# Attention scores as two float32r matmuls of stacked high and low parts

## The diff under test

Queries and keys are split into a float32r high part and the rest. The 64 rows that held zeros now hold data: keys are stacked as high over low, queries as high twice and low twice, and two float32r matmuls in place of a float32 one make the scores. The mask is added by a float32r matmul. ScalarE makes the high parts, GpSimd the low ones (VectorE for the window's keys), and transfers within SBUF bring them to the other half of the partitions. In the order of the engines, exponentials run two jobs ahead instead of three, and the division comes one job later, ahead of the copy.

```diff
+def fox_high(nc, act, t, p, par):
+    c = p + 6
+    if par == 0:
+        nc.scalar.activation(t.qkvT[:, c], t.qkvT[:, c], ACT.Copy, scale=SCALE).then_inc(t.f_scaled, 1)
+        act.wait_ge(t.f_scaled, p + 1)
+    nc.scalar.activation(t.qh[0][par][half(par)], t.qkvT[half(par), c], ACT.Copy).then_inc(t.f_hi, 1)
+    nc.scalar.activation(t.kk[par][half(par)], t.qkvT[half(par), p + 10], ACT.Copy).then_inc(t.f_hi, 1)
+def fox_low(nc, pool, t, p, par):
+    pool.wait_ge(t.f_hi, p * 4 + (2 * par + 1))
+    nc.gpsimd.tensor_tensor(t.ql[0][par][half(par)], t.qkvT[half(par), p + 6],
+                            t.qh[0][par][half(par)].bitcast(F32), ALU.subtract).then_inc(t.f_lo, 1)
+    pool.wait_ge(t.f_hi, p * 4 + (2 * par + 2))
+    key = t.qkvT[half(par), p + 10]
+    nc.gpsimd.tensor_tensor(key.bitcast(F32R), key, t.kk[par][half(par)].bitcast(F32), ALU.subtract) \
+        .then_inc(t.f_lo, 1)
+def fox_pair(sp, t, p, par):
+    sp.wait_ge(t.f_hi, p * 4 + (2 * par + 1))
+    sp.dma_start(t.qh[0][par][half(1 - par)].bitcast(F32), t.qh[0][par][half(par)].bitcast(F32)).then_inc(t.f_landed[par], 16)
+    sp.wait_ge(t.f_lo, p * 4 + (2 * par + 1))
+    sp.dma_start(t.ql[0][par][half(1 - par)].bitcast(F32), t.ql[0][par][half(par)].bitcast(F32)).then_inc(t.f_landed[par], 16)
+    sp.wait_ge(t.f_lo, p * 4 + (2 * par + 2))
+    sp.dma_start(t.kk[par][half(1 - par)].bitcast(F32), t.qkvT[half(par), p + 10]).then_inc(t.f_landed[par], 16)
...
 # values stage
+            fox_pair(sp, t, 0, 0)
             sp.wait_ge(fv, 4)
...
+            fox_pair(sp, t, 0, 1)
+            for g in range(2):
+                sp.wait_ge(k_lo, g + 1)
+                sp.dma_start(t.k_pair[half(1 - g), g].bitcast(F32), t.qkvT[half(g), 4]).then_inc(k_landed, 16)
...
+            fox_high(nc, act, t, 0, 0)
             act.wait_ge(fv, 1)
...
+            act.wait_ge(turned, 4)
+            fox_high(nc, act, t, 0, 1)
...
             for par in range(2):
-                nc.gpsimd.memset(t.q_st[(1 - par) * HD:(2 - par) * HD, :, par], 0.0).then_inc(t.q_zero, 1)
-            pool.wait_ge(t.q_zero, 2)
-            nc.gpsimd.tensor_copy(t.k_st[:, 0], t.qkvT[:, 10]).then_inc(t.k_fox, 1)
+                fox_low(nc, pool, t, 0, par)
...
 # attention, score
-                    mm = nc.tensor.matmul(flat[:, o:o + x], q_st[:, br, par, n * P:(n + 1) * P],
-                                          k_st[:, br, k0 + h:k0 + h + x], start=True, stop=not diag)
+                    k = t.k_pair[:, i // 2, k0 + h:k0 + h + x] if br else t.kk[par][:, k0 + h:k0 + h + x]
+                    nc.tensor.matmul(flat[:, o:o + x], t.qh[br][par][:, n * P:(n + 1) * P], k, start=True, stop=False)
+                    mm = nc.tensor.matmul(flat[:, o:o + x], t.ql[br][par][:, n * P:(n + 1) * P], k,
+                                          start=False, stop=not diag)
                     if diag:
-                        mm = nc.tensor.matmul(flat[:, o + x - P:o + x], t.ident[:], t.mask[:],
+                        mm = nc.tensor.matmul(flat[:, o + x - P:o + x], t.ident_r[:], t.mask_r[:],
                                               start=False, stop=True)
...
 # ScalarE
-                    run(i, last, j, (exp, AHEAD_S), (copy, 1))
+                    run(i, last, j, (exp, AHEAD_E), (copy, 1))
                     if j == 0:
                         after(act, scored, i * NJ)
-                        stage(1, i, q_win)
+                        stage_window(i)
                     if j == FOX and not last:
                         after(act, scored, i * NJ + FOX)
-                        stage(0, i + 7, q_fox)
+                        for par in range(2):
+                            fox_high(nc, act, t, i + 1, par)
...
 # VectorE
-                    run(i, last, j, (maximum, AHEAD_S), (denominator, 0), (negate, AHEAD_S), (invert, 0),
-                        (copy, 1), (divide, 0))
+                    run(i, last, j, (maximum, AHEAD_S), (denominator, 0), (negate, AHEAD_S), (invert, 0))
+                    if j:
+                        divide(i, j - 1)
+                    run(i, last, j, (copy, 1))
+                divide(i, NJ - 1)
```

More of the change, by code:

```diff
@@ L547, in _, with half @@
                 mm.then_inc(summed, 1)
+def half(par):
+    return slice(par * HD, (par + 1) * HD)
+def fox_high(nc, act, t, p, par):
+    c = p + 6
+    if par == 0:
+        if not isinstance(p, int):
+            hold(act, t)
+        nc.scalar.activation(t.qkvT[:, c], t.qkvT[:, c], ACT.Copy, scale=SCALE).then_inc(t.f_scaled, 1)
+        act.wait_ge(t.f_scaled, p + 1)
+    if not isinstance(p, int):
+        hold(act, t)
+    nc.scalar.activation(t.qh[0][par][half(par)], t.qkvT[half(par), c], ACT.Copy).then_inc(t.f_hi, 1)
+    nc.scalar.activation(t.kk[par][half(par)], t.qkvT[half(par), p + 10], ACT.Copy).then_inc(t.f_hi, 1)
+def fox_low(nc, pool, t, p, par):
+    pool.wait_ge(t.f_hi, p * 4 + (2 * par + 1))
+    if not isinstance(p, int):
+        hold(pool, t)
+    nc.gpsimd.tensor_tensor(t.ql[0][par][half(par)], t.qkvT[half(par), p + 6],
+                            t.qh[0][par][half(par)].bitcast(F32), ALU.subtract).then_inc(t.f_lo, 1)
+    pool.wait_ge(t.f_hi, p * 4 + (2 * par + 2))
+    if not isinstance(p, int):
+        hold(pool, t)
+    key = t.qkvT[half(par), p + 10]
[8 more added lines that the diff above has]
+    sp.dma_start(t.kk[par][half(1 - par)].bitcast(F32), t.qkvT[half(par), p + 10]).then_inc(t.f_landed[par], 16)
 def values(nc, m, t, a):
@@ L563, in values @@
     negf_out = m.sem("v_negF_out")
-    first_q = [t.q_st[par * HD:(par + 1) * HD, 0, par] for par in range(2)]
+    k_hi = m.sem("v_window_key_high")
+    k_lo = m.sem("v_window_key_low")
+    k_landed = m.sem("v_window_key_landed")
+    consts = m.sem("v_consts")
     vchunks = [5, 14, 15, 16, 17]
@@ L580, in _ @@
                     .then_inc(t.negf_in[par], 16)
-            sp.wait_ge(bands, 16 * 5)
+            fox_pair(sp, t, 0, 1)
+            for g in range(2):
+                sp.wait_ge(k_lo, g + 1)
+                sp.dma_start(t.k_pair[half(1 - g), g].bitcast(F32), t.qkvT[half(g), 4]).then_inc(k_landed, 16)
+            sp.wait_ge(bands, 16)
+            sp.wait_ge(k_landed, 32)
         @block.tensor
@@ L603, in _ @@
             nc.scalar.activation(fe[:], fe[:], ACT.Ln, bias=1.0).then_inc(fx, 1)
[L604 to L607, removed]
+            act.wait_ge(turned, 4)
+            fox_high(nc, act, t, 0, 1)
+            for g in range(2):
+                nc.scalar.activation(t.k_pair[half(g), g], t.qkvT[half(g), 4], ACT.Copy).then_inc(k_hi, 1)
+            nc.scalar.activation(t.ident_r[:], t.ident[:], ACT.Copy).then_inc(consts, 1)
+            nc.scalar.activation(t.mask_r[:], t.mask[:], ACT.Copy).then_inc(consts, 1)
         @block.gpsimd
@@ L611, in _ @@
             nc.gpsimd.memset(one[:], 1.0).then_inc(fo, 1)
-            pool.wait_ge(turned, 2 * len(vchunks))
+            pool.wait_ge(fo, 1)
             for par in range(2):
-                nc.gpsimd.memset(t.q_st[(1 - par) * HD:(2 - par) * HD, :, par], 0.0).then_inc(t.q_zero, 1)
-            pool.wait_ge(t.q_zero, 2)
-            nc.gpsimd.tensor_copy(t.k_st[:, 0], t.qkvT[:, 10]).then_inc(t.k_fox, 1)
+                fox_low(nc, pool, t, 0, par)
         @block.vector
@@ L640, in _ @@
                                           m.psum[:, 2 + u % 4].rearrange("p (i c) -> p i c", c=P)).then_inc(copied, 1)
+            for g in range(2):
+                dve.wait_ge(k_hi, g + 1)
+                key = t.qkvT[half(g), 4]
+                nc.vector.tensor_tensor(key.bitcast(F32R), key, t.k_pair[half(g), g].bitcast(F32), ALU.subtract) \
+                    .then_inc(k_lo, 1)
             dve.wait_ge(sinks, 16)
@@ L660, in attention @@
     AHEAD_S = 3
-    q_st, k_st, nf = t.q_st, t.k_st, t.nf
+    AHEAD_E = 2
+    nf = t.nf
     scs = [m.at(f"at_scores{x}", [P, S], kb) for x, kb in enumerate((184, 188, 11, 203.75))]
@@ L673, in attention @@
     flat = m.psum[:].rearrange("p b n -> p (b n)")
-    q_zero, q_fox, k_fox, negf_in = t.q_zero, t.q_fox, t.k_fox, t.negf_in
-    q_win = m.sem("at_staged_q_window")
-    k_win = m.sem("at_staged_k_window")
+    negf_in = t.negf_in
+    w_scaled = m.sem("at_window_scaled")
+    w_hi = m.sem("at_window_high")
+    w_lo = m.sem("at_window_low")
+    w_landed = [m.sem(f"at_window_pair_landed{i}") for i in range(2)]
     b_win = m.sem("at_staged_band")
@@ L742, in load, with window @@
                 sp.dma_start(nf[:, par], row.partition_broadcast(P)).then_inc(negf_in[par], 16)
+            def window(i):
+                for par in range(2):
+                    sp.wait_ge(w_hi, i * 2 + (par + 1))
+                    sp.dma_start(t.qh[1][par][half(1 - par)].bitcast(F32), t.qh[1][par][half(par)].bitcast(F32))                         .then_inc(w_landed[par], 16)
+                    sp.wait_ge(w_lo, i * 2 + (par + 1))
```

(63 more changed lines are left out.)

## The program it belongs to

```python
# windowed attention (8 query heads, 2 key heads), keys of this block and the one before
logits = jnp.einsum('bnqhgd,bnkhd->bnhgqk', q, kb) * (HEAD_DIM ** -0.5)
logits = jnp.where(valid, logits + bias, NEG)
p = softmax(concatenate([logits, sink]))[..., :-1]
o = jnp.einsum('bnhgqk,bnkhd->bnqhgd', p, vb)
# forgetting attention (8 heads), all keys up to the query
s = jnp.einsum('bqhd,bkhd->bhqk', qi, k) * (HEAD_DIM ** -0.5)
s = s + Fi[..., :, None] - F[:, :, None, :]
s = jnp.where(kpos <= qpos, s, NEG)
p = softmax(s);  o = jnp.einsum('bhqk,bkhd->bqhd', p, v)
```

## The kernel as it stood

| | before |
|---|---|
| time, median of 3 | 3577.2 us |
| time of the profiled execution | 3577.78 us |
| its span in the trace | 3576.0 us |
| TensorE busy (share of the span) | 3332.3 us (93%) |
| VectorE busy | 2558.7 us (72%) |
| ScalarE busy | 1194.1 us (33%) |
| GpSimd busy | 1856.5 us (52%) |
| first and last exponential of attention (start) | 489.4 and 776.3 us |

### One profiled run, no edit

How to read it: one execution, slowest core, us unless ns; L and a number is a source line. 1 busy time by engine, 2 the same in 40 slices (tenths; PEclk the granted TensorE clock), 3 DMA queues, 4 the chain that set the end, 5 groups by cost and what they waited for, 6 DMA issues and landing times.

```text
span 3576.0 us, 49451 instructions
## 1 busy us (share of the span) xinstructions
PE 3332.3 (93%) x17307; PEld 2838.3 (79%) x17307; DVE 2558.7 (72%) x4990; ACT 1194.1 (33%) x2314; POOL 1856.5 (52%) x1087
## 2 busy tenths in 40 slices
PE   4999988888979997999999979999999999999997
PEld 3888766777868887888888868888888888888885
DVE  4111046653259998988988788888888888888888
ACT  3112135541132223666666522222222222222222
POOL 2991000003124434333333377777777877877876
PEclk8999989999999999999999989999999999999998
DMA  5443210013222212666666688888888888888886
GB/s 192 130 127 104 82 48 13 12 54 107 117 84 81 85 67 98 220 224 243 227 214 238 225 285 263 272 265 267 262 268 273 263 268 259 278 263 260 273 263 208
DMA packets 406217, 668.76 MB, mean 187 GB/s; under 512 B 217888, under 2 KB 269160, under 8 KB 403312
## 3 DMA queue, kind: packets, MB, share of 16 engines
q1 hardware_dynamic: 325040, 371.35, 32.3%
q0 software_dynamic: 78656, 286.30, 24.5%
q10 hardware_dynamic: 2304, 8.39, 0.6%
HBM read 567.35 MB, written 97.55 MB: 186 GB/s over the span
## 4 chain that ended last, share of the span: by engine, by line
PE 44%; DVE 10%; DMA 4%; ACT 1%; POOL 1%; issue 0%; SPq 0%; DVEq 0%; ACTq 0%; POOLq 0%
PE psum L2142 10%; PE psum L2143 10%; PE psum L2144 10%; PE psum L366 4%; PE psum L365 4%; PE psum L364 4%; DMA g_row<-in_expert_down,rows_of 4%; DVE g_hot L1838 3%; DVE g_hot L1817 2%; DVE g_hot L1821 2%; DVE g_row L1828 2%; PE psum L1298 1%; POOL ga_downT_lo L1290 1%; PE psum L1299 1%; PE psum L1300 1%; PE psum L1779 1%
## 5 line engine op out<-in xcount | busy, mean ns | idle before, releaser
L2142 PE MATMUL psum<-e_u_hi,e_w_hi 128*128 128x512 f32 x1536 | 600.3, 391 | 22.0 <-POOL e_w_lo L2366 16.0
L2143 PE MATMUL psum<-e_u_lo,e_w_hi 128*128 128x512 f32 x1536 | 599.7, 390 | 0.0
L2144 PE MATMUL psum<-e_u_hi,e_w_lo 128*128 128x512 f32 x1536 | 598.9, 390 | 0.0
L2248 DVE SCALAR_TENSOR_TENSOR acc<-e_row,e_row_weights,acc 128x1024 f32<-128x1024 f32 x256 | 478.1, 1868 | 19.9 <-DMA e_row<-in_expert_up,rows_of 12.0
L2232 DVE TENSOR_TENSOR acc<-acc,psum 128x512 f32<-128x512 f32 x508 | 337.7, 681 | 164.4 <-PE psum L2144 163.4
L2373 POOL TENSOR_TENSOR e_u_lo<-e_up,e_u_hi 128x1024 fp32r<-128x1024 f32 x128 | 387.2, 3025 | 53.3 <-ACT e_u_hi L2172 52.8
L2360 POOL DMA_INDIRECT e_row<-in_expert_up,rows_of x256 | 330.1, 1290 | 64.6 <-issue 53.4
L2142 PEld LDWEIGHTS psum<-e_u_hi,e_w_hi 128*128 128x128 f32 x1536 | 289.6, 189 | 81.4 <-POOL e_w_lo L2366 16.2
L2172 ACT ACTIVATE e_u_hi<-e_up 128x1024 fp32r<-128x1024 f32 x128 | 135.9, 1062 | 643.8 <-DMA e_up<-in_expert_up 419.6
L2144 PEld LDWEIGHTS psum<-e_u_hi,e_w_lo 128*128 128x128 f32 x1536 | 289.3, 188 | 60.7
L2143 PEld LDWEIGHTS psum<-e_u_lo,e_w_hi 128*128 128x128 f32 x1536 | 289.5, 188 | 58.3
(11 more groups left out here) (281 smaller groups left out, 8024.5 us busy)
## 6 DMA issues: line engine op xcount, KB each, us to landing
e_up<-in_expert_up SPq DMA_DIRECT2D x128, 512.0 KB, 5.8
gate_table<-g_table SPq DMA_DIRECT2D x12, 4096.0 KB, 13.3
e_table<-gate_table SPq DMA_DIRECT2D x128, 384.0 KB, 7.2
e_left<-gelus_ahead SPq DMA_DIRECT2D x76, 384.0 KB, 7.1
e_left<-in_expert_downT SPq DMA_DIRECT2D x51, 512.0 KB, 4.7
ga_downT<-in_expert_downT SPq DMA_DIRECT2D x49, 512.0 KB, 4.2
gelus_ahead<-ga_gelu SPq DMA_DIRECT2D x48, 384.0 KB, 2.6
pw_raw<-in_w_in SPq DMA_DIRECT2D x34, 512.0 KB, 3.8
```

The costliest lines, as they stand in the source:

```text
L2142: nc.tensor.matmul(to, W_hi[:, q, rows], U_hi[:, q, cols], start=c == mine[0], stop=False)
L2143: nc.tensor.matmul(to, W_hi[:, q, rows], U_lo[:, q, cols], start=False, stop=False)
L2144: mm = nc.tensor.matmul(to, W_lo[:, q, rows], U_hi[:, q, cols], start=False, stop=c == mine[-1])
L2248: nc.vector.scalar_tensor_tensor(out=mine, in0=ring[r][:], scalar=weights[:, k:k + 1], in1=mine, op0=ALU.mult, op1=ALU.add).then_inc(r_use ...
```

## Measured

Run time stayed within half a per cent, down by 0.36%.

The changed kernel takes 3563.14 us (median of 8 runs, 3557.91 to 3571.54) against 3576.84 us for the kernel before in the same comparison. The ratio is 0.9964, with a 95% interval from 0.9953 to 0.9974: 13.7 us faster, a third of the 42 us forecast, and outside the range of 3518 to 3555 us.

A forecast was written before the change was run, and what follows sets the result against it. TensorE was taken to bound the forgetting half, latencies and order the window half. Four pairs at 9.4 + 2.5 - 1 us, less 2 us of preparation, gave 42 us less: 3535 us, range 3518 to 3555.

The forecast's parts named there:

- The forgetting half is bound by TensorE, and cheaper scores shorten it: Forgetting half: TensorE sets the pace; scores give 7.6 us less, masks 1.8, all on the path: 9.4 us a pair.
- the sum: Whole kernel: 4 x (9.4 + 2.5 - 1) - 2 = 42 us less, giving 3535 us.
- The new order frees the window half: 2.5 us: Window half: exponential and division no longer stand ahead of awaited work; 2.5 us back of 24.
- Subtractions and transfers fit beside the halves: Both halves: subtractions of about 2.4 us each, four and two a pair, and the transfers fit beside them.
- Five copies in place of two cost 1 us a pair: ScalarE copies in one place: three more, about 3.2 us, should cost some 1 us a pair.
- Longer preparation: 2 us: Before the first pair: the longer preparation costs about 2 us.
- The way that was named for a slower end, operands landing late: Next pair's operands land 15 us late at three turns, preparation costs as much: 60 against 42, 3595 us; slower 0.03.

The follow-up runs named there:

- the copies of 8 columns: From the changed kernel, the five ScalarE copies of pairs 2 to 4 take 8 columns instead of 1024: 3562.18 us, ratio 0.9954 to the kernel before.

## Looking back

### Why the prediction was wrong

The kernel became 13.7 us faster, not 42. The main cause: the work that makes the split operands of the next pair of heads stands in the way of the window half of this one (its last 16 jobs; the first 16 are its forgetting half), twice over, and TensorE's clock falls with it. In the first three pairs' window halves ScalarE makes five copies in a row (5.2 us), behind which exponentials wait, and VectorE's tiny additions that make the denominators wait out GpSimd's subtractions (1.70 us instead of 0.15). With either of the two, TensorE is starved and is granted only 1.2 GHz for a large part of the half: in the change about 24 us of the first and 14 of the second and third. The half then takes 28.8 to 30.2 us with both, and 28.0 to 29.0 with either one, where the kernel before took 25.6 to 26.3. With the copies spread over the jobs and the denominators in a form that doesn't wait, and nothing else altered, the same halves took 21.1 us at the full 2.4 GHz, and the kernel 3539.3 us instead of 3563.1: 23.8 us. With the copies alone spread it took 3562.5 us, with the denominators alone in the other form 3559.4. Point by point:

- **The forgetting half is bound by TensorE, and cheaper scores shorten it.** Right, and the size nearly so, in part by luck: forecast 9.4 us a pair, measured 35.8 / 4 = 9.0. But 1.7 of those come from the new order of the engines: with it alone, and the scores still in float32, the four halves fell by 6.8 us. The matmuls bring (180.4 - 151.4) / 4 = 7.3. Not all of what TensorE saves lay on the path: against the new order alone its busy time in these halves falls by 8.6 us a pair, and its idle time grows by 1.4. The scores of 1024 keys cost 1.00 us after, where the sum had taken 0.93 from a stage of other float32r matmuls; the mask fell further than forecast, from 0.22 to 0.06 us in place of 0.11.
- **The new order frees the window half: 2.5 us.** Right: with the new order alone the first three of these halves went from 25.9 to 22.8 us on average. It was hidden in the change by what follows.
- **Subtractions and transfers fit beside the halves.** This step failed. By busy time they do fit (GpSimd 9.3 of 28.8 us), but each VectorE addition of two tensors in SBUF that met a GpSimd subtraction ended only with it, and VectorE works in a fixed order, so everything behind the 128x1 addition waits too. With the copies spread and this wait left in, the three halves took 84.6 us in place of 63.3: 7.1 us a pair, where the sum had nothing. In the form of a TENSOR_SCALAR all 64 additions took 0.21 us. The transfers did fit: with both waits gone the halves took 21.1 us with all transfers in them.
- **Five copies in place of two cost 1 us a pair.** This step failed too: the copies took 5.2 us as foreseen, but TensorE's wait was 3.3 to 4.0 us, and the clock was at half around it. With the denominators in the form that doesn't wait and the copies left in a row, the three halves took 86.8 us in place of 63.3: 7.8 us a pair. What 14 to 24 us at half speed would cost was not in the sum. The two costs don't add up, as either wait alone is nearly as bad as both. Together these two steps made three window halves 10.1 us longer in place of 4.5 shorter; the last half, which has neither, went from 26.84 to 22.97 us. The trace of before had a warning: in its first pair TensorE idled 1.75 us behind two copies, and the clock read 0.56 and 0.59 in the next four microseconds (busy time by stretch of the kernel before, the clock is the third number from the end):

```profile
542.00:544.00 2.00, 2.00 (x11) 1.77 (x10) 1.03 (x6) 0.31 (x2) 0.00 (x0) 0.56 0.00 0
544.00:546.00 2.00, 2.00 (x11) 1.71 (x11) 1.09 (x7) 0.92 (x5) 0.00 (x0) 0.59 0.00 0
```

- **Longer preparation: 2 us.** Mis-sized: 9.3 us, and the 2 had been put without a working. Waiting for the window keys' transfers only ahead of the first window job gave 6.2 of them back (30.2 to 24.1 us), and the kernel took 3555.4 us in place of 3563.1; the keys are not needed for 16 jobs, and the wait stood at the end of the stage. By the timelines the remaining 3.1 arise on the path of the forget sums, which no run tested alone: their scan on VectorE starts 1.7 us later, behind ScalarE's copies, and takes 4.32 us in place of 2.28 beside GpSimd's subtractions.
- **The sum.** Forecast -37.6 in the forgetting halves, -6 in the window halves and +2 ahead. The traces have -35.8, +6.2 (10.1 less 3.9) and +9.3. The way that was named for a slower end, operands landing late, isn't what happened: in the trace TensorE waits for no transfer at the turn from one pair to the next.

What stays open: how the loss in a window half divides between the waits themselves and the half clock that comes with them, and why the clock fell in the first pair already before TensorE's longest idle time. The gaps ahead of that fall, 0.40 and 0.59 us, don't explain it by themselves: the kernel without the two waits had gaps of 0.39 and 0.59 us at the same place and kept its clock. No kernel here held the clock up and kept the waits, and none tried the row of five copies with exponentials still three jobs ahead. What made TensorE's idle time in the forgetting halves grow isn't known either.

### What to carry to other kernels

Work that fits into an engine's idle share must also fit into its order: ask of every helper instruction what stands behind it in that engine's queue, and whether it can run beside what the neighbouring engine does then. Where two waits cover the same stretch, removing one can show next to nothing (0.7 and 3.8 us here, where both gave 23.8); remove both before a theory is given up, and put a long row of staging copies between the jobs, one at a time. Let an engine wait for a transfer where its data are first read, not at the end of the stage that sent it, and measure a part of a change that needs no new operands, here the order, by itself.

### What the hardware showed

- VectorE's TENSOR_TENSOR on two 128x1 tensors in SBUF took 0.15 us alone and up to 1.70 us in the change, 2.01 us with the copies of 8 columns and 2.19 us with the copies spread, while a GpSimd TENSOR_TENSOR ran, and ended with it within 0.03 us; its TENSOR_SCALAR of the same sizes took 0.21 us throughout, and a score maximum with one tensor in PSUM took 0.42 us inside such a subtraction. It holds the other way round: a GpSimd subtraction of 2.35 us took 4.33 us beside a VectorE scan of two tensors. The Trainium skill states this in "SBUF — State Buffer", section "SBUF: two separate sides": a VectorE instruction with two SBUF inputs and a GpSimd one that reads SBUF share a pair of ports, which whoever starts first holds for its whole instruction. The traces agree, with these numbers.
- In the change TensorE's clock went to 1.2 GHz around 537 us, after gaps of 0.40 and 0.59 us, and stayed there until about 561 us, although TensorE was busy 2.00 of 2.00 us in several stretches of that time. With the copies spread and the denominators as a TENSOR_SCALAR it kept 2.4 GHz through the same gaps (0.39 and 0.59 us) and through halves in which it was busy only 16.80 of 21.1 us. Busy time at half speed looks like a full engine: 24.77 of 30.19 us, most of them at 1.2 GHz, were the same 123 matmuls as 16.80 of 21.14.
